# A decoder layer on prompt and sample tokens: the sample tokens ride with prompt blocks instead of following them

## The edit

The second program is gone. The sample's projections are added to those of prompt block 0, on the same weight tiles; its preparation stands ahead of that block's last four gate tiles. Its 16 states are 18 steps, spread as the filler between block 0's recurrences. Its normalization goes into block 1's recurrences, its branch products into block 1's, its output product and query into the post part of block 1, which runs in block 2. The 16 caches are loaded one at a time during blocks 2 to 7, and each sequence's attention is done between the `qkv` projection tiles of blocks 3 to 7. The rest of its post part rides with the last block's. `LEAD` becomes 0. The sample's large buffers are now views of prompt buffers: three weight slots (the `ph` entries of the plan) hold state operands in block 0, `XF` holds the delta-rule states and later the keys, `FA` the retention states; the stores of new states go through SyncE's queue ahead of its weight loads. The final norm's gain shares a buffer with `hnT2` and is loaded in every block.

```diff
-LEAD = 8
+LEAD = 0
 NORM_TURNS = 2
+S_NORM = 1
 FF_TILES = [(c0, min(WC, DFF - c0)) for c0 in range(0, DFF, WC)]
...
-    plan = full("w_xk") + full("w_xv") + full("w_xk") + proj + branch
+    plan = full("w_xk") + full("w_xv") + full("w_xk") + proj + [("ph", n, 0, 0, 0) for n in range(3)] + branch
     for _ in range(NBLK - 1):
         plan += proj + post + branch
-    return plan + post + proj + branch + post, len(proj), len(branch), len(post)
+    return plan + post, len(proj), len(branch), len(post)
 
...
+        PH = [plan.index(("ph", n, 0, 0, 0)) for n in range(3)]
+        QKk, BV, Rr = [fv(wslot[i % NSLOT])[0:NS, :] for i in PH]
+        SGin = [XF[:, 0:1024], XF[:, 1024:2048]]
+        SRin = [fv(FA)[:, 0:1024], fv(FA)[:, 1024:2048]]
+        KR, EGB, kTg = fv(FA)[0:NS, 2048:2560], fv(FA)[:, 2560:2688], fv(FA)[:, 2688:2816]
+        RV, KMr = fv(hnT2)[0:NS, :], fv(P.xn[0])[0:NS, :]
...
+        SEQS = {blk: list(range(*r)) for blk, r in ((3, (0, 4)), (4, (4, 7)), (5, (7, 10)), (6, (10, 13)), (7, (13, 16)))}
...
+        def pe_smix(E):
+            for s in range(NS + 2):
+                b = s - 1
+                if 0 <= b < NS:
+                    E.wait_ge("s_srb", b); E.wait_ge("s_fm", "qTr")
+                    bb = E.take(("sbo", b), 1, "s_or", b)
+                    for h in range(RH):
+                        for c in range(2):
+                            ins = E.e.matmul(pb(bb, 1, h * 2 + c), lhsT=SRob[:, h * 256 + c * 128: h * 256 + (c + 1) * 128], rhs=qTr[:, h * NS + b: h * NS + b + 1],
+                                             start=True, stop=True)
+                    ins.then_inc(*K.to("s_b", b))
+                    E.wait_ge("s_r", b); E.wait_ge("s_kmg", b)
+                    bu = E.take(("sgu", b), 2, "s_sg", (b, GH - 1))
+                    for h in range(GH):
+                        ins = E.e.matmul(PS[:, bu * 512 + h * 128: bu * 512 + (h + 1) * 128], lhsT=QKk[:, h * 128:(h + 1) * 128], rhs=Rr[:, h * 128:(h + 1) * 128],
+                                         start=True, stop=True)
+                    ins.then_inc(*K.to("s_u", b))
+                yield
+                b = s - 2
+                if 0 <= b:
+                    E.wait_ge("s_sgb", b); E.wait_ge("s_l2", "q")
+                    bo = E.take(("sgo", b), 1, "s_og", b)
+                    for h in range(GH):
+                        ins = E.e.matmul(pb(bo, 1, h), lhsT=SGob[:, h * 128:(h + 1) * 128], rhs=qTg[:, h * NS + b: h * NS + b + 1], start=True, stop=True)
+                    ins.then_inc(*K.to("s_o", b))
+                yield
+                b = s
+                if b < NS:
+                    E.wait_ge("s_kmr", b); E.wait_ge("pj", pj_key("rv", 768))
+                    ba = E.take(("sra", b), 2, "s_sr", (b, RH - 1))
+                    for h in range(RH):
+                        ins = E.e.matmul(PS[:, ba * 512 + h * 256: ba * 512 + (h + 1) * 256], lhsT=KMr[:, h * 128:(h + 1) * 128], rhs=RV[:, h * 256:(h + 1) * 256],
+                                         start=True, stop=True)
+                    ins.then_inc(*K.to("s_a", b))
+                    E.wait_ge(f"s_gdn_in{b % 2}", b); E.wait_ge("s_l2", "ks")
+                    bk = E.take(("sgk", b), 2, "s_r", b)
+                    for h in range(GH):
+                        ins = E.e.matmul(PS[0:NS, bk * 512 + h * 128: bk * 512 + (h + 1) * 128], lhsT=kTg[:, h * NS:(h + 1) * NS], rhs=SGin[b % 2][:, h * 128:(h + 1) * 128],
+                                         start=True, stop=True)
+                    ins.then_inc(*K.to("s_k", b))
+                yield
+                yield
+                yield
+
+        def dve_smix(E):
+            for s in range(NS + 2):
+                b = s - 1
+                if 0 <= b < NS:
+                    S, bu = SGin[b % 2], K.bank(("sgu", b))
+                    E.wait_ge("s_u", b); E.wait_ge("s_k", b)
+                    for h in range(GH):
+                        sl = slice(h * 128, (h + 1) * 128)
+                        E.e.scalar_tensor_tensor(out=S[:, sl], in0=S[:, sl], scalar=EGB[:, b * 8 + h:b * 8 + h + 1], in1=PS[:, bu * 512 + h * 128: bu * 512 + (h + 1) * 128],
+                                                 op0=ALU.mult, op1=ALU.add).then_inc(*K.to("s_sg", (b, h)))
+                yield
+                yield
+                b = s
+                if b < NS:
+                    S, ba, bk = SRin[b % 2], K.bank(("sra", b)), K.bank(("sgk", b))
+                    E.wait_ge("s_a", b); E.wait_ge(f"s_ret_in{b % 2}", b)
+                    for h in range(RH):
+                        sl = slice(h * 256, (h + 1) * 256)
+                        E.e.scalar_tensor_tensor(out=S[:, sl], in0=S[:, sl], scalar=float(_GAM[h]), in1=PS[:, ba * 512 + h * 256: ba * 512 + (h + 1) * 256],
+                                                 op0=ALU.mult, op1=ALU.add).then_inc(*K.to("s_sr", (b, h)))
+                    E.wait_ge("s_k", b)
+                    if b:
+                        E.wait_ge("s_u", b - 1)
+                    else:
+                        slot_free(E, PH[2])
+                    E.e.tensor_tensor(out=Rr, in0=PS[0:NS, bk * 512: bk * 512 + 1024], in1=BV, op=ALU.add).then_inc(*K.to("s_r", b))
+                yield
+                yield
+                yield
+
...
+        def io_cache(E, b):
+
+            if b:
+                E.wait_ge("s_red", (b - 1, 1))
+            E.e.dma_start(out=Kc[:, :].rearrange("m (t d) -> m t d", d=D), in_=cmk[b].rearrange("(t m) d -> m t d", m=128)).then_inc(*K.to("s_kc", b, 16))
+            for n in range(2):
+                E.e.dma_start(out=QB[n], in_=qmid[b:b + 1, n * 512:(n + 1) * 512].partition_broadcast(128)).then_inc(*K.to("s_q", (b, n), 16))
+            if b:
+                E.wait_ge("s_vcb", (b - 1, 3))
+            for n in range(4):
+                E.e.dma_start(out=Vc[n], in_=cmv[b][n // 2 * 128:(n // 2 + 1) * 128, n % 2 * 512:(n % 2 + 1) * 512]).then_inc(*K.to("s_vc", (b, n), 16))
...
+        def dve_sscore(E, b):
+            E.wait_ge("s_q", (b, 1)); E.wait_ge("s_kc", b)
+            if b:
+                E.wait_ge("s_pm", b - 1)
+            for n in range(4):
+                k = Kc[:, n * 512:(n + 1) * 512]
+                E.e.tensor_tensor(out=k, in0=k, in1=QB[n % 2], op=ALU.mult).then_inc(*K.to("s_pr", (b, n)))
+            for mt in range(2):
+                E.wait_ge("s_pr", (b, mt * 2 + 1))
+                E.e.tensor_reduce(out=SCs[:, mt * 4: mt * 4 + 4], in_=Kc[:, mt * D:(mt + 1) * D].rearrange("p (h d) -> p h d", d=XHD), axis=AXX,
...
+        def at_tile(blk, o):
+
+            j, stage = divmod(o // WC, 3)
+            seqs = SEQS.get(blk, [])
+            return (seqs[j], stage) if j < len(seqs) else (None, None)
...
+                if blk == 0:
+                    pe_sproj(E, kind, ncols, o, i, t)
+                if kind == "qkv":
+                    b, stage = at_tile(blk, o)
+                    if stage == 2:
+                        pe_soutput(E, b)
...
-        def mixers(E, blk, ret, setup, chain, rec, gn, rn, post):
+        def mixers(E, blk, ret, setup, chain, rec, gn, rn, post, snorm):
 
             r = ret(E, blk)
-            merge_with(post, setup(E, blk, 0))
+            merge_with(post, setup(E, blk, 0), *([snorm(E)] if blk == S_NORM else []))
             for tau in range(NT):
...
+        rides = lambda blk: (QX if blk == S_NORM else None, QF if blk == LAST else None)
...
+        def pe_all(E):
             E.wait_ge("setup_dve", "all")
             pe_mem(E)
             pe_pre(E, 0)
+            pe_norm(E, QI, (SB, "in"))
             for blk in range(NBLK):
                 pe_proj(E, blk)
-                post = pe_post(E, P, blk - 1) if blk else iter(())
+                post = pe_post(E, P, blk - 1, *rides(blk - 1)) if blk else pe_smix(E)
                 for _ in range(LEAD):
                     next(post, None)
-                mixers(E, blk, pe_ret, pe_setup, pe_chain, pe_rec, pe_gn, pe_rn, post)
-                merge(pe_branches(E, P, blk))
+                mixers(E, blk, pe_ret, pe_setup, pe_chain, pe_rec, pe_gn, pe_rn, post, pe_snorm)
+                merge(pe_branches(E, P, blk, Q if blk == S_NORM else None))
                 if blk < LAST:
                     pe_pre(E, blk + 1)
-            merge(pe_post(E, P, LAST))
-
...
+            cast(12)
+            io_sload(E, 0); io_sload(E, 1)
+            cast(NW_PROJ - 21)
+            io_tabs(E, 1)
+            cast(NSLOT - 3)
+            for b in range(2, NS):
+                io_sload(E, b)
+            cast(NW_BRANCH - NSLOT + 3)
+            io_x_norm(E, 1)
...
+                for b in SEQS.get(blk + 1, []):
+                    if b == SEQS[blk + 1][0]:
+                        E.wait_ge("y_out", blk - 1); E.wait_ge("s_xmid", 0); E.wait_ge("s_qmid", NQ - 1)
+                        for g in range(2):
```

(136 more changed lines are left out.)

1081 lines of the change are left out of this document (487 added, 594 removed).

## What the kernel has to compute

```python
def layer(x, s_ret, s_gdn, conv_buf, mk, mv, pos0, ...):
    y, s_ret, s_gdn, conv_buf = mixer_block(rmsnorm(x, norm_mix_g), s_ret, s_gdn, conv_buf, pos0, ...)
    x = x + y
    x = x + cross_attn(rmsnorm(x, norm_x_g), mk, mv, w_xq, w_xo)
    x = x + swiglu(rmsnorm(x, norm_ffn_g), w_gate, w_up, w_down)
    return x, s_ret, s_gdn, conv_buf

xp, ... = layer(xp, zeros, zeros, zeros, mk_p, mv_p, 0, *lw)                               # 2048 tokens
xs, ... = layer(xs, state_ret, state_gdn, state_conv, cache_mem_k, cache_mem_v, PAST_LEN, *lw)  # 1 token each
```

## Baseline

| what | value |
|---|---|
| time, median of 3 runs | 3556.73 us (3552.86 to 3558.01) |
| the profiled execution's own time | 3535.3 us |
| its span, slowest core | 3533.8 us |
| spans of the eight cores | 3509.5 to 3533.8 us |
| busy: TensorE, VectorE, ScalarE, GpSimd | 2326.0, 1808.7, 1327.2, 241.9 us |
| mean granted TensorE clock, that core | 0.799 |
| read from HBM, written | 551.39 MB, 77.80 MB |

### Profiler output for the unedited kernel

The page is one execution under the profiler, slowest core; times in us unless marked ns, Lnnn a source line. Parts: engine busy times, 40 slices in busy tenths (PEclk is TensorE's granted clock), DMA queues, the critical chain, the costliest instruction groups (busy, mean ns, idle before and its releaser), DMA issues. The chain is left out here.

```text
span 3533.8 us, 58177 instructions; the slowest of 8 cores (3509.5 to 3533.8 us)
## 1 busy us (share of the span) xinstructions
PE 2326.0 (66%) x19382; PEld 1828.9 (52%) x19382; DVE 1808.7 (51%) x3450; ACT 1327.2 (38%) x2914; POOL 241.9 (7%) x297
## 2 busy tenths in 40 slices
PE   2555577656786778677777858777785724367554
PEld 1433365545665557466655746665574622255322
DVE  0234755416666655656666566666656202444472
ACT  0234435313653454365345436544543202111131
POOL 1110001110000000000000000000000000112150
PEclk9776698876998989699888979888897966555565
DMA  7994379993634545373454537345453597233595
GB/s 126 198 199 83 57 221 206 191 223 115 211 120 153 187 140 191 123 230 108 153 186 149 185 127 235 98 148 186 161 171 120 196 89 252 73 119 136 194 314 202
DMA packets 281006, 581.19 MB, mean 164 GB/s; under 512 B 48128, under 2 KB 151952, under 8 KB 280688
## 3 DMA queue, kind: packets, MB, share of 16 engines
q1 hardware_dynamic: 151344, 429.60, 38.3%
q0 software_dynamic: 129376, 147.88, 20.8%
HBM read 551.39 MB, written 77.80 MB: 178 GB/s over the span
## 5 line engine op out<-in xcount | busy, mean ns | idle before, releaser
L375 PE MATMUL PS<-hnT_p,wslot 128*128 128x256 bf16 x7424 | 935.2, 287 | 161.4 <-DVE hnT_p L359 63.8
L375 PEld LDWEIGHTS PS<-hnT_p,wslot 128*128 128x128 bf16 x7424 | 746.0, 103 | 309.2 <-issue 185.0
L712 DVE SCALAR_TENSOR_TENSOR tmpA_p<-CIN_p,cw,tmpA_p 128x256 f32<-128x256 f32 x576 | 279.0, 484 | 62.8 <-DVE tmpA_p L712 1.8
L1479 PE MATMUL PS<-wslot,FA_p 128*128 128x256 bf16 x1408 | 170.9, 281 | 74.1 <-DMA wslot<-scr 37.5
L968 PE MATMUL PS<-WA_p,WB_p 128*128 128x128 bf16 (+1 forms) x512 | 119.9, 288 | 107.5 <-ACT WA_p L1073 77.1
L1479 PEld LDWEIGHTS PS<-wslot,FA_p 128*128 128x128 bf16 x1408 | 139.0, 101 | 97.8 <-issue 78.5
L1545 DVE TENSOR_TENSOR FA_p<-tmpA_p,PS 128x256 bf16<-128x256 f32 x176 | 73.3, 420 | 216.6 <-PE PS L375 147.5
L1531 DVE TENSOR_TENSOR XF_p<-XF_p,PS 128x256 f32<-128x256 f32 x128 | 53.6, 418 | 161.4 <-PE PS L1479 153.3
L709 DVE TENSOR_SCALAR tmpA_p<-CIN_p,cw 128x256 f32<-128x256 f32 x192 | 67.8, 353 | 130.1 <-ACT CIN_p L663 128.5
L384 PE MATMUL PS<-wslot,FA_p 128*128 128x256 bf16 x1024 | 125.7, 276 | 10.6 <-DMA wslot<-w_out 7.5
L968 PEld LDWEIGHTS PS<-WA_p,WB_p 128*128 128x128 bf16 x512 | 57.6, 113 | 140.3 <-issue 133.3
(11 more groups left out here) (392 smaller groups left out, 4836.3 us busy)
## 6 DMA issues: line engine op xcount, KB each, us to landing
wslot<-scr SPq DMA_DIRECT2D x692, 512.0 KB, 4.8
scr<-wslot SPq DMA_DIRECT2D x90, 512.0 KB, 7.6
wslot<-w_in POOLq DMA_DIRECT2D x36, 512.0 KB, 22.6
ARENA_s<-cmk POOLq DMA_DIRECT2D x16, 1024.0 KB, 7.1
ARENA_s<-cmv POOLq DMA_DIRECT2D x16, 1024.0 KB, 9.2
wslot<-scr SPq DMA_DIRECT2D x32, 384.0 KB, 5.8
XF_p<-xp POOLq DMA_DIRECT2D x8, 1024.0 KB, 5.2
ORX_p<-xp POOLq DMA_DIRECT2D x8, 1024.0 KB, 6.8
```

Of the source, the lines that this page charges most:

```text
L375: ins = E.e.matmul(pb(b, ntok), lhsT=wv(t, k, ncols, j * 128, 128), rhs=src[:, k * ntok:(k + 1) * ntok], start=(k == 0), stop=(k == nk - 1))
L712: E.e.scalar_tensor_tensor(out=CACC[r][:], in0=CIN[cc % 8][:, i:i + TB], scalar=cw[:, i * 24 + cc:i * 24 + cc + 1], in1=CACC[r][:], op0=AL ...
L1479: ins = E.e.matmul(pb(b, WC)[0:P.tw, :], lhsT=P.FA[:, kk * P.tb + tau * P.tw: kk * P.tb + (tau + 1) * P.tw], rhs=wv(tiles[g][1], k, WC, 0, ...
```

## On the chip

The kernel now needs 9.0% less time.

The kernel after takes 3239.0 us (median; 3557.37 us before), a ratio of 0.9105 with a 95% interval of 0.9084 to 0.9125.

What follows compares the result with a forecast made beforehand. The sample's serial stage held some 665 us at the end; terms of 25 + 120 + 60 + 20 + 13 + 35 = 273 us come back, 392 saved, about 25 of it lost to unseen stalls: 3190 us, range 3080 to 3330.

Steps and rivals of the forecast that it cites:

- the second pass over the sample tokens: Sample stage at the end of the span, a serial chain of some 665 us; the change takes all of it off.
- The 16 states in block 0: Interleaved with block 0's recurrences, where TensorE is little busy; 32 MB of state traffic through two buffers paces them, 120 us added.
- Preparation: Sample's preparation before the last gate tiles of block 0's projections: costs about 25 us.
- The small projection products: Sample's projections in block 0: small matmuls hide where TensorE waits for weights, 3.94 us ahead of one tile.
- Cross-attention over the caches: Rides in projections: VectorE operations of 1.22 us and 2.5 MB per sequence beside weights; 4 us exposed per sequence, 60 in all.
- Eight post steps no longer ahead of the recurrences: Without the eight leading steps TensorE waits longer for the setup but has their work as filler later: nothing either way.
- The longer wait that the forecast names: TensorE's wait for the setup's VectorE, longer than 9.06 us without the eight leading steps.
- Post in block 2: The sample's post part riding in block 2: 20 us added.
- block 1 (norms and branches): The sample's norms and branches: 13 us added.
- the last post: The last post, still at the end of the kernel: 35 us.
- the 25 us kept for stalls: Of the 392 us saved, about 25 us was expected to go to stalls not seen.

## Looking back

### Why the prediction came out right, and what in it was wrong

The forecast was 3190 us, 3080 to 3330; the kernel takes 3239.0. **The main cause is the one forecast:** the second pass over the sample tokens, 652.5 us at the end of the span with TensorE busy for 324 us of it, is gone, and its work in prompt blocks costs 326.5 us there plus 30.7 us of draining. Forecast were 665 us off and 298 back. Of the two largest terms that come back, the reason given was wrong for one and half right for the other.

- **The 16 states in block 0, forecast as 120 us, paced by state traffic through two buffers.** Wrong mechanism, and too small. The stage grew by 174.6 us (125.3 to 299.9), and three float32 products of the states keep TensorE busy for 162.6 us of it. With those products' operands read as bf16 the products took 47.0 us and the stage 232.0; with 28 MB of the state traffic left out it stayed at 303.9 us. TensorE's idle time in block 0 had been counted as room for these products, though the forecast itself had two of them at 115 us and the old recurrences had only 57 us of TensorE idle time (125.3 - 68.2), spread in many waits of at most 8 us. Even that was not filled: the stage has 65 us of TensorE idle time now (299.9 - 234.7), so the new products stand almost whole on top of the old stage.
- **Preparation, forecast 25 us.** The end of block 0's projection came 23.7 us later (it grew by 35.5 us, 188.0 to 223.5, and the stretch ahead of it lost 11.8). The preparation's own products and waits take 20.5 us of it (293.5 to 314.0 us of the span). The small projection products, 34 us of TensorE's time, hid in the waits for weights as forecast: all but 3 us of them leaves no trace in the length.
- **Cross-attention over the caches, forecast as 60 us, 4 per sequence, of VectorE work and of loads beside the weights.** Too small, and only half of the reason was right. The projections of blocks 3 to 7 grew by 68.6 us in all (517.0 to 585.6). That number flatters the forecast, because these projections no longer hold the eight leading post steps: with the eight steps put back, so that these blocks differ from the old ones mainly by the caches, projections and recurrences together took 1562.9 us where the kernel before has 1475.8, 87.1 us more, 5.4 per sequence. The loads do not set the price: with VectorE's score work cut the projections summed to 580.8 us, with ScalarE's copies and table loads cut to 583.3, with both cut to 536.8, all loads kept. Per sequence VectorE spends 4.6 us on scores and ScalarE 5.7 us on copies, an exponential and two table loads, largely at the same time; with either one cut, the other still made TensorE wait 2.9 to 4.5 us at its next in-order product (block 4). The forecast had no term for ScalarE.
- ScalarE's price by the profile is 1.28 us per table load, two per sequence. The Trainium skill, "ScalarE: Activation LUTs", section "What ACT_TABLE_LOAD costs", gives about 1283 ns for the load and 1380 ns more for a drain. The load agrees; the drain is not seen, since load, exponential, load and the next activation's start lie within 2.8 us, and the measurement decides.
- **Eight post steps no longer ahead of the recurrences, forecast as neither way.** Right as far as the stages show: with them put back, block 2's projection took 7.0 us more and its recurrences 6.8 us less. The kernel with them ran at 0.9140 of the kernel before (0.9102 to 0.9179), with overlapping intervals. The longer wait that the forecast names was there, some 11.7 us per block where it had been 9.1.
- **The rest.** Post in block 2: 8 us for 20 forecast; block 1 (norms and branches): -0.7 for 13; the last post: 24.1 us more (162.2 to 186.3) for 35. The stretch behind block 0's recurrences grew by 9.2 us (28.9 to 38.1), which had no term.
- **Not priced at all: the end.** The sample's stage had covered the drain of the prompt's last stores. Now 30.7 us pass behind the last norm product. Without three stores of single floats on every core it was 13.9 us, and a wait of 31.55 us for weights in the last down product went too. That wait was there before the change (26.59 us), so only the end behind it is a cost of the change; without the stores the kernel ran at 0.9022 of the kernel before instead of 0.9105.

That the time lies in the range is owed to its width and in part to luck. By the two profiled executions 357.2 us came back for 298 forecast: the states (54.6 us over), the caches (25.1 over, counted with the recurrences of their blocks in the kernel itself), the end (30.7) and the stretch behind block 0's recurrences (9.2) were met by terms forecast too high and by the 25 us kept for stalls, some 63 us together, and 12.5 us less were taken off. By the medians the saving is 318 us for 367 forecast, 49 us short, where the range left room for 140.

### What to carry to other kernels

What is gained by moving a serial stage into a parallel one is about its idle time, not its whole length: here a stage of 652.5 us with TensorE busy for 324 came back as 357 us. Sum each engine's busy time over guest and host, stage by stage, before counting idle time as room: in block 0 the sum on TensorE was 68 + 163 = 231 us, and the stage ended 69 us above even that: TensorE's idle time there, 57 us before, is 65 us now. A guest that puts work on two engines of one in-order chain may have to be made cheap on both before much shows: here the two cuts gave 4.8 and 2.3 us alone and 48.8 together, in part at a higher clock. And when the last stage is removed, look at what it had hidden: stores that were free behind it become the end of the kernel.

### What the runs showed of the hardware

Float32 products of the same shape kept TensorE busy 3.5 times as long as bf16 ones (57.3 to 16.2 us for key by state), in stages with a mean granted clock of 0.61 and 0.55. The Trainium skill, "FP8 and Floating Point Precision", section "TensorE Precision Notes", speaks of four passes for true float32. The trace has two records per product, and the three products took 3.0, 3.5 and 3.8 times as long (45.3 to 14.9, 57.3 to 16.2 and 60.0 to 15.9 us), so a little under four.

With three stores of 3072 single floats at the end of each core's work, TensorE on the slowest core waited 31.55 us for weights in the last down product; without them on any core, 0.55. That core's own stores were issued only behind the wait, so it is other cores' stores that fit as the cause; this was not tried apart.

The same recurrences, with the same instructions, took 194.2 us in block 4 and 206.9 in block 5 of one execution, without the small stores:

```profile
1843.45:2037.67 194.22, 141.83 (x1313) 117.41 (x1314) 119.22 (x218) 91.92 (x185) 7.00 (x12) 0.85 0.44 148
2171.07:2377.97 206.90, 159.27 (x1312) 127.51 (x1313) 119.82 (x218) 92.38 (x185) 7.02 (x12) 0.74 0.43 139
```

VectorE, ScalarE and DMA did the same; the granted clock, a mean of its two levels of 1.2 and 2.4 GHz, was 0.74 of full speed instead of 0.85, and TensorE was busy for 17 us more. Recurrences that are some 12 us longer at a lower clock come and go between executions; what sets them off stays open.
